# Modulated feed-forwards: gate and up products of 512 and 256 columns in thirteen chunks, and mixer work reordered

**Profile.** How to read it: one execution, slowest core, us unless ns; L and a number is a source line. 1 busy time by engine, 2 the same in 40 slices (tenths; PEclk the granted TensorE clock), 3 DMA queues, 4 the chain that set the end, 5 groups by cost and what they waited for, 6 DMA issues and landing times.

```text
span 2489.0 us, 40331 instructions
## 1 busy us (share of the span) xinstructions
PE 2442.1 (98%) x15597; PEld 2237.0 (90%) x15597; DVE 1785.9 (72%) x2196; ACT 1393.1 (56%) x1964; POOL 239.3 (10%) x385
## 2 busy tenths in 40 slices
PE   7999999999999999999999999999999999999998
PEld 6989999899999998998989799999989989999897
DVE  6879966665766897667676766666676676689765
ACT  4654457544554766546555655555655465576653
POOL 5140011100100220000000100000010000022000
PEclk8999999999999999999999999999999999999999
DMA  9669954565666446665655366565565665554563
GB/s 371 216 227 399 350 158 136 176 239 193 206 199 203 158 156 212 202 203 200 200 183 178 119 235 201 185 219 202 178 213 199 204 205 202 186 167 165 191 200 132
DMA packets 345625, 508.21 MB, mean 204 GB/s; under 512 B 9797, under 2 KB 296604, under 8 KB 341404
## 3 DMA queue, kind: packets, MB, share of 16 engines
q1 hardware_dynamic: 340368, 494.11, 58.8%
q0 software_dynamic: 4320, 11.47, 1.3%
q10 hardware_dynamic: 812, 0.91, 0.1%
HBM read 504.62 MB, written 1.84 MB: 203 GB/s over the span
## 4 chain that ended last, share of the span: by engine, by line
PE 86%; DVE 6%; ACT 3%; issue 2%; DMA 1%; POOL 1%; DVEq 0%; SPq 0%; ACTq 0%; POOLq 0%
PE B L726 20%; PE B L727 10%; PE Y L687 9%; PE Y L689 9%; PE Y L688 9%; PE B L687 7%; PE B L689 7%; PE B L688 7%; DVE w_lo L2240 1%; ACT w_hi L1578 1%; DVE M L2250 1%; DMA M<-in_w_ada 1%; ACT junk L1615 1%; PE B L744 1%; PE B L1092 1%
## 5 line engine op out<-in xcount | busy, mean ns | idle before, releaser
L2240 DVE TENSOR_TENSOR w_lo<-raw,w_hi 128x2048 fp32r<-128x2048 f32 (+2 forms) x406 | 925.3, 2280 | 172.0 <-ACT w_hi L1578 171.9
L1578 ACT ACTIVATE w_hi<-raw 128x2048 fp32r<-128x2048 f32 (+2 forms) x410 | 775.8, 1895 | 337.4 <-PE B L727 211.3
L726 PE MATMUL B<-h_both,w_hi 128*128 128x512 f32 x2304 | 760.5, 382 | 0.0
L727 PE MATMUL B<-h_both,w_lo 128*128 128x256 f32 x2304 | 628.0, 273 | 0.0
L726 PEld LDWEIGHTS B<-h_both,w_hi 128*128 128x128 f32 x2304 | 435.5, 189 | 60.4
L727 PEld LDWEIGHTS B<-h_both,w_lo 128*128 128x128 f32 x2304 | 442.2, 192 | 1.9
L2250 DVE TENSOR_TENSOR xn<-B,xn 128x256 f32<-128x256 f32 (+1 forms) x296 | 114.4, 427 | 295.0 <-ACT xn L1609 290.2
L687 PE MATMUL B<-h_both,w_hi 128*128 128x256 f32 x1148 | 318.5, 277 | 1.1 <-DVE w_lo L2240 1.1
L689 PE MATMUL B<-h_both,w_lo 128*128 128x256 f32 x1148 | 315.7, 275 | 0.0
L688 PE MATMUL B<-h_both,w_hi 128*128 128x256 f32 x1148 | 315.7, 275 | 0.0
L687 PE MATMUL Y<-w_hi,a_hi 128*128 128x512 f32 x812 | 308.4, 380 | 0.0
(11 more groups left out here) (387 smaller groups left out, 3557.4 us busy)
## 6 DMA issues: line engine op xcount, KB each, us to landing
raw<-in_ffn_w_in SPq DMA_DIRECT2D x160, 1024.0 KB, 5.0
raw<-in_ffn_w_out SPq DMA_DIRECT2D x88, 1024.0 KB, 4.9
raw<-in_w_gate_up SPq DMA_DIRECT2D x40, 1024.0 KB, 6.7
M<-in_w_ada SPq DMA_DIRECT2D x37, 1024.0 KB, 9.0
raw<-in_hgrn_w_in SPq DMA_DIRECT2D x28, 1024.0 KB, 5.3
raw<-in_w_down SPq DMA_DIRECT2D x22, 1024.0 KB, 5.0
raw<-in_ffn_w_in SPq DMA_DIRECT2D x32, 512.0 KB, 4.8
raw<-in_diff_w_in SPq DMA_DIRECT2D x12, 1024.0 KB, 5.0
```

Source lines behind the costliest of these rows:

```text
L726: pe.matmul(B[banks[c]], hi[:, s], h_both[:, k].rearrange("p t a j -> p (a j) t"), start=k == 0, stop=False)
L727: mm = pe.matmul(B[banks[c]][:, 0:S], lo[:, s], tokens_of(h_hi[:, k]), start=False, stop=k == KD - 1)
L1578: act.activation(w_hi[st.n % RING][:, 0:n], source[:, 0:n], ACT.Copy).then_inc(unit_rounded, 1)
L2240: dve.tensor_tensor(w_lo[s][:, 0:n], home(st.r)[0][:, 0:n], w_hi[s][:, 0:n].bitcast(F32), ALU.subtract).then_inc(unit_split, st.step("", u ...
```

**Starting point.**

- time, median of 3 runs: 2490.49 us (2490.47 to 2493.8)
- profiled execution: 2490.84 us, span 2489.0 us
- TensorE (PE) busy: 2442.1 us, 98%
- VectorE (DVE) busy: 1785.9 us, 72%
- ScalarE (ACT) busy: 1393.1 us, 56%
- GpSimd (POOL) busy: 239.3 us, 10%
- mean granted TensorE clock: 0.996 of full speed
- chain that ended last: PE 86%, DVE 6%, ACT 3%

**Task.**

```python
def swiglu(h, w_gate_up, w_down):            # D_FF = 2816
    g, u = jnp.split(h @ w_gate_up, 2, axis=-1)
    return (jax.nn.silu(g) * u) @ w_down

def first_block(x, c, ...):                  # DEPTH = 2: M0, F0, M1, F1
    c_act = jax.nn.silu(c)
    for l in range(DEPTH):
        mod = (c_act @ w_ada[l] + b_ada[l])[:, None, :]
        shift_a, scale_a, gate_a, shift_f, scale_f, gate_f = jnp.split(mod, 6, axis=-1)
        h = rmsnorm(x, g_mix_pre[l]) * (1.0 + scale_a) + shift_a
        y = hybrid_mixer(h, ...)             # decayed, blocked and latent attention, 16 heads
        x = x + gate_a * rmsnorm(y, g_mix_post[l])
        h = rmsnorm(x, g_ffn_pre[l]) * (1.0 + scale_f) + shift_f
        x = x + gate_f * rmsnorm(swiglu(h, w_gate_up[l], w_down[l]), g_ffn_post[l])
    return x

# second block, DEPTH_2 = 4, layers i = 0..3: a feed-forward (ia), a mixer (im:
# hgrn, differential attention, pooling, hgrn), a second feed-forward (ib)
def diff_attention(x, w_in, lam, subln_w, w_out, layer):
    ...
    w = p[:, :, 0] - lam_full * p[:, :, 1]
    return jnp.einsum('bhqk,bhkv->bhqv', w.astype(v.dtype), v)
    ...
    o = rmsnorm_2(o, subln_w) * (1.0 - lam_init)
    return o.reshape(B, S, D_MODEL) @ w_out
```

**Patch.**

`wide` becomes true for F1 in `second` and `c2` to `c9` (nine chunks) and for F0 in `c6` to `c9` (four chunks), so their gate and up units go through `stationary_wide`, with the copies of ScalarE and the additions of VectorE that this needs. The sum of the modulation's gate row for F1 and the multiplication by its gain (`gate_of_last`) move from inside the chunks to behind the last chunk. In the differential attention ScalarE squares the values before it copies them out, where it copied first, and VectorE takes the running maxima ahead of the splits in steps 8, 10, 12, 13 and 16. In the hybrid mixers the squares of the first group, its normalisation (layer 0) and one split of the output weights move.

```diff
         def wide(p, tag):
-            return folded(p) and tag in ("second", "loop")
+            return folded(p) and tag in ("second", "loop") or p == "F1" and tag in ("second", *chunks_of(p)) or p == "F0" and tag in ("c6", "c7", "c8", "c9")
...
                 def body(tag, prev):                       # TensorE
-                    if folded(p):
+                    if folded(p) or wide(p, prev):
                         pe.wait_ge(vector_step, st.at(f"{p}.{prev}.gate_joined", back))
                     else:
                         pe.wait_ge(scalar_step, st.at(f"{p}.{prev}.silu", back))
+                    if p == "F0" and wide(p, tag) and not wide(p, prev):
+                        pe.wait_ge(vector_step, st.at("F0.post"))
...
-                if folded(p):
+                if wide(p, "second"):
...
                 body("last", names[-1])
+                after("last")
...
             def gate_of_last(c):
-                if c == 6:
+                if c == "last":
                     pe.wait_ge(job_summed, st.at("F1.acc2"))
                     sum_rows("F1.rows2", acc[:, D:2 * D], (2, 3))
...
                     act.wait_ge(unit_multiplied, st.at(f"{p}.{tag}.{'gate' if before else 'up'}"))
-                    if folded(p) and before:
+                    if wide(p, tag):
                         move_low(p, tag, "gate", GATE_BANKS)
...
                 def squares(u):                            # ScalarE, diff
                     act.wait_ge(tensor_step, st.at(f"{p}.o{4 * u + 3}"))
-                    copy(do[:, :, u * CH:u * CH + CH], shape3(B[diff_values[u]], 2)).then_inc(scalar_step, st.step(f"{p}.oc{u}"))
                     if u:
                         act.wait_ge(vector_step, st.at(f"{p}.oss{u - 1}"))
                     act.activation(tmp[:, 0:2 * S], B[diff_values[u]], ACT.Square).then_inc(scalar_step, st.step(f"{p}.osq{u}"))
+                    copy(do[:, :, u * CH:u * CH + CH], shape3(B[diff_values[u]], 2)).then_inc(scalar_step, st.step(f"{p}.oc{u}"))
...
                def scaled(tag):                           # VectorE, feed-forward
...
+                    elif wide(p, tag):
+                        dve.wait_ge(unit_multiplied, st.at(f"{p}.{tag}.gate"))
+                        join(tag, "gate", GATE_BANKS)
...
                 group_to_h("mla")                          # VectorE, hybrid mixer
                 if l == 0:
-                    lo_of("out3")
+                    at("out3")
+                    dve.wait_ge(unit_rounded, st.units(st.n + 1, 1))
+                    lo_part(0, D)
                 normed("moba")
                 if l == 0:
+                    lo_second(2 * D)
                     lo_of("out1")
...
                 def normed(u):                             # VectorE, diff
+                    dve.wait_ge(scalar_step, st.at(f"{p}.oc{u}"))
                     dve.wait_ge(gpsimd_step, st.at(f"{p}.ors{u}"))
...
-                    if s in (0, 1, 2, 4, 5, 7, 8):
+                    if s in (0, 1, 2, 4, 5, 7):
                         lo(KD * CH)
-                    elif s in (10, 12, 13, 16):
-                        lo(2 * D)
                     if s < 16:
                         maxima(s)
                     if s == 9:
                         to_out(0)
+                    if s == 8:
+                        lo(KD * CH)
+                    elif s in (10, 12, 13, 16):
+                        lo(2 * D)
...
             def gate_of_last(c):                           # VectorE
-                if c == 7:
+                if c == "last":
                     gate_gain("F1", post[1], "F1.rows2", "F1.gain", (2, 3))
```

More of the change, by code:

```diff
@@ L952, in body @@
                         stationary(B[0], f"{p}.{tag}.gate")
-                        pe.wait_ge(vector_step, st.at(f"{p}.{prev}.{'up_joined' if folded(p) else 'mul'}", back))
+                        pe.wait_ge(vector_step, st.at(f"{p}.{prev}.{'up_joined' if folded(p) or wide(p, prev) else 'mul'}", back))
                         stationary(B[1], f"{p}.{tag}.up")
@@ L964, in ffn @@
                 (first_pair_folded if folded(p) else first_pair)(p, (0, 1), (f"{p}.first.gate", f"{p}.first.up"))
-                if folded(p):
+                if wide(p, "second"):
                     def halfway():
                         pe.wait_ge(vector_step, st.at(f"{p}.first.mul"))
-                        spread_inverse(p, B[2])
+                        if folded(p):
+                            spread_inverse(p, B[2])
                     stationary_wide(GATE_BANKS, f"{p}.second.gate", halfway)
@@ L977, in ffn @@
                 mm.then_inc(tensor_step, st.step(f"{p}.first.turned"))
-                if folded(p):
-                    pe.wait_ge(scalar_step, st.at(f"{p}.inverse.ev"))
+                if wide(p, "second"):
+                    if folded(p):
+                        pe.wait_ge(scalar_step, st.at(f"{p}.inverse.ev"))
                     stationary_wide(UP_BANKS, f"{p}.second.up")
@@ L1394, in values @@
                         elif j == 12:
-                            pe.wait_ge(scalar_step, st.at(f"{p}.osq2"))
+                            pe.wait_ge(scalar_step, st.at(f"{p}.oc2"))
                     o = B[diff_values[j // 4]][:, t * CH + h % 2 * P:t * CH + h % 2 * P + P]
@@ L1713, in body @@
                     act.wait_ge(unit_multiplied, st.at(f"{p}.{tag}.{'gate' if before else 'up'}"))
-                    if folded(p) and before:
+                    if wide(p, tag):
                         move_low(p, tag, "gate", GATE_BANKS)
-                        act.wait_ge(vector_step, st.at(f"{p}.{tag}.scaled"))
+                        act.wait_ge(vector_step, st.at(f"{p}.{tag}.{'scaled' if folded(p) else 'gate_joined'}"))
                         act.activation(tmp[:, 0:2 * S], gate_scaled, ACT.Silu).then_inc(scalar_step, st.step(f"{p}.{tag}.silu"))
@@ L1888, in mixer1 @@
                         exponentials(s)
+                    if s == 7:
+                        group_squares("fox", 0)
                     if s == 1:
@@ L1896, in mixer1 @@
                         hi_of("out3")
-                    if s == 7:
-                        group_squares("fox", 0)
-                    elif s == 10 and l:
+                    if s == 10 and l:
                         group_to_h("fox")
@@ L2702, in mixer1 @@
                     elif s == 8:
-                        if l:
-                            normed("fox")
+                        normed("fox")
                     elif s == 9:
```

**Effect.** New time over old: 1.0014, so close to no change.

| | before | changed |
|---|---|---|
| time, median | 2491.06 us (20 runs, 2490.19 to 2494.51) | 2495.22 us (20 runs, 2492.81 to 2495.89) |
| ratio | 1 | 1.0014, 95% interval 1.0008 to 1.0019 |
| profiled execution, span | 2490.84, 2489.0 us | 2495.18, 2493.4 us |
| PE busy | 2442.1 us | 2445.2 us |
| DVE busy | 1785.9 us | 1803.4 us |

The account below looks back on a forecast made before the run. TensorE, busy in 98% of the span, was taken as the bound. The terms -3.1 - 1.5 - 0.3 - 0.3 + 0.6 + 0.3 = -4.3 us gave 2486.2 us, between 2482.5 and 2489.8 us.

Parts of the forecast that it names:

- VectorE's additional work: First wide chunk of F0, with three jobs: VectorE may be pushed past TensorE, put at 0.6 us more.
- Gain of the wide form: Feed-forwards F0 and F1: the wide form saves 0.24 us a chunk, 3.1 us over thirteen chunks.
- Load of VectorE: F0's four wide chunks: in the slower case VectorE, late, gives up its 1.5 us of additions in every one.
- the gain row at F1's end: End of F1: the row moves ahead of a weight split, perhaps 0.3 us more; its whole 2 us in the slower case.
- the strongest way to a slower kernel: F0's additions and F1's gain row together lose 8 us against gains of about 5 us; 2493 us, no separate chance given.
- Differential attention: Waits of 3.6 us for the running maxima: 1.5 us taken back by the order, 0.3 us more by earlier squares.
- M0: Hybrid mixer M0: the moved split may give 0.3 us less.

**Why the prediction was wrong.**

Names used here: F0 and F1 are the two modulated feed-forwards, M0 is the hybrid mixer ahead of F0, 1m the differential attention. The wide form makes a unit from one product of 512 columns and one of 256, the narrow form from three of 256.

**The main cause is a wait that the sum left out.** The forecast was 4.3 us less; the kernel came out 4.2 us slower (2495.22 against 2491.06 us). The change has TensorE wait, ahead of the first wide chunk of F0 (c6), until VectorE has made F0's gain row, because the wide form needs the two banks that the gain row still reads. TensorE was ready 7.55 us earlier and stood still, and its clock was at half for 6.8 us, 4.6 us of them after the restart. With this wait alone in the kernel before, the time rose from 2491.13 to 2500.37 us; with the wide form of F0 started one chunk later, where the wait is already met, the changed kernel fell from 2495.22 to 2484.61 us, and its F0 was 9.6 us shorter in the trace. Against the kernel before, F0 of the changed kernel takes 9.2 us more: 7.55 us of gap and some 2.3 us of half clock, less 1.0 us for four wide chunks; the 0.4 us left are not taken apart. The line stood in the diff. The prediction doesn't mention it, and put down for the first wide chunk only VectorE's additional work (0.6 us). It should have looked up when VectorE makes that row: in the DVE timeline of before it ends at 259.6 us, while TensorE began c6 at 252.0 us.

**Gain of the wide form: right.** The forecast had 0.24 us a chunk, from chunks 15.90 us apart in the narrow form and 15.66 us in the wide one. F1 shows 15.66 us in the changed kernel and is 2.0 us shorter for nine chunks. F1 alone made wide gave 2488.63 us against 2491.11 us, with an interval of 0 to 0.18% less, which 2.1 us fit. The matmuls of a chunk fall from 144 to 112 and hardly any time goes with them: the columns streamed are the same in number, and 768 columns took 0.335 us in three products and 0.327 us in two.

**Load of VectorE, and the gain row at F1's end: mechanisms named as the strongest way to a slower kernel, and absent.** TensorE's waits for weight splits in F0 were 0.6 us after and 0.8 us before, although VectorE had four more additions in each of four chunks. In F1 TensorE had no new wait. The 2493 us given for that case was close to the time measured by luck, since another mechanism made it.

**Differential attention: right mechanism, wrong size.** 1.5 us were set down for putting the maxima ahead of the weight splits and 0.3 us for the earlier squares. The stage became 5.4 us shorter; with the maxima ahead of the splits alone the kernel took 2485.99 us against 2491.11 us. The estimate took only a part of the 3.6 us that TensorE waited for maxima. A split of 2.3 us stood in front of the maxima and held up the next scores and what follows them: with the order alone these waits fell from 3.6 to 0.7 us, and TensorE's waits for the inputs of the output product fell with them (1.9 to 0.7 us).

**M0: the wrong sign.** 0.3 us less was forecast for a moved split, 2.9 us more came in the profiled execution. TensorE had gaps of 1.01 and 0.26 us near 108 us before and one of 1.44 us after, and then the granted clock was at half for 6.8 us. This spell isn't the change's alone. The times of each kernel fall mostly into two groups some 2 to 3 us apart, and the profiles put the spell into the upper one. The kernel before was in the upper group in 5 of its 20 executions, the changed one in 17 of 20. With the hybrid mixers' order alone 8 of 11 executions were in the upper group, against 8 of 28 of the kernel before beside them, but the ratio, 1.0004 (0.9995 to 1.0013), shows no certain difference of its own. Why the share is higher stays open. The gap of 1.44 us isn't enough: the kernel with F0 wide one chunk later had it too, and full clock behind it. Nor does the time at which the gaps end sort the profiles: 108.70, 108.85 and 109.16 us with the spell, 108.55 to 109.07 us without.

The spans add up: 2489.0 + 2.9 (M0) + 9.2 (F0) - 2.0 (F1) - 0.3 (up to 1m) - 5.4 (1m) = 2493.4 us, the span measured.

**What to carry to other kernels.**

Each wait that a change adds is a term of the sum. Find in the trace of before when the awaited instruction ends and when the waiting engine gets there; here 7.6 us lay open between 252.0 and 259.6 us. If the difference is positive, start the new form one step later, where the wait is already met: here that turned 0.14% slower into 0.26% faster. In an engine's program, put the short operation that another engine waits for ahead of the long one that nobody needs yet: here that gave 5.1 us.

**What the hardware showed that was not expected.**

A gap of 7.5 us in TensorE is charged more than once: the granted clock was 0.69 over the 7.4 us after the restart (0.66 over the 10 us around it), and a product of 512 columns with one of 256 took 0.64 us, against 0.33 us at full clock. With the wait alone in the kernel before, 5 us of the half clock fell into the gap, where they cost nothing, and 5.4 us behind it.

A gap of 1.44 us, in a stretch of M0 where TensorE was busy 85% of 10 us, was also followed by 6.8 us at half clock in the changed kernel, and wasn't in the kernel with F0 wide one chunk later. Gaps of about 1.0 and 0.26 us in the same place were followed by it in one profile (of the differential attention's order alone) and not in four others (the kernel before, the wait alone, the maxima alone, F1 alone), so that times of one kernel lie 3 us apart in two groups.

The profile gave "issue" as the releaser of both gaps of 7.5 us, though VectorE's gain row ended them; with the releaser unnamed, the timeline of the other engines at that instant told more than the view of waits.
